# Cross stage: the order of VectorE's work within a tile, and the place of a clear on GpSimd

**Trace summary.** The page is one execution under the profiler, slowest core; times in us unless marked ns, Lnnn a source line. Parts: engine busy times, 40 slices in busy tenths (PEclk is TensorE's granted clock), DMA queues, the critical chain, the costliest instruction groups (busy, mean ns, idle before and its releaser), DMA issues. The chain is left out here.

```text
span 2464.1 us, 32224 instructions
## 1 busy us (share of the span) xinstructions
PE 2206.2 (90%) x9915; PEld 1712.9 (70%) x10029; DVE 1762.5 (72%) x2067; ACT 1253.8 (51%) x1592; POOL 547.8 (22%) x527
## 2 busy tenths in 40 slices
PE   5899997988986699999999999999999999999950
PEld 3666675866775577777777777777777777777730
DVE  3156735643465578798899797899988787977768
ACT  3133334213331456576677565676666556655543
POOL 1000002311024213123232141224322131211125
PEclk9999998997997799999999999999999999999975
DMA  4410004004321678798799697899988687966658
GB/s 116 77 35 18 26 22 137 1 5 148 128 105 52 224 274 320 253 362 308 287 357 363 222 370 260 324 370 357 358 300 291 228 310 262 343 219 224 227 218 321
DMA packets 257947, 543.19 MB, mean 220 GB/s; under 512 B 38860, under 2 KB 59060, under 8 KB 256866
## 3 DMA queue, kind: packets, MB, share of 16 engines
q1 hardware_dynamic: 229192, 506.17, 57.7%
q0 software_dynamic: 21040, 35.51, 3.9%
q10 hardware_dynamic: 7658, 0.75, 0.2%
HBM read 519.78 MB, written 41.80 MB: 228 GB/s over the span
## 5 line engine op out<-in xcount | busy, mean ns | idle before, releaser
L2105 DVE TENSOR_TENSOR w_rest<-raw_piece,w_rounded 128x2048 fp32r<-128x2048 f32 x414 | 929.4, 2286 | 106.6 <-ACT w_rounded L2022 106.4
L2022 ACT ACTIVATE w_rounded<-raw_piece 128x2048 fp32r<-128x2048 f32 x414 | 771.8, 1917 | 67.1 <-issue 37.8
L1889 PE MATMUL ex_h<-w_rounded,uT 128*128 128x512 f32 x1088 | 442.1, 406 | 3.3 <-issue 3.3
L1891 PE MATMUL ex_h<-w_rounded,uT 128*128 128x512 f32 x1088 | 429.8, 395 | 0.0
L1890 PE MATMUL ex_h<-w_rest,uT 128*128 128x512 f32 x1088 | 429.7, 395 | 0.0
L1839 POOL TENSOR_TENSOR spare<-spare 128x1 f32<-128x1 f32 x69 | 104.9, 1521 | 966.0 <-DVE y_rows L2185 527.8
L1889 PE MATMUL ex_y<-w_rounded,actT 128*128 128x512 f32 x544 | 232.7, 428 | 11.6 <-DVE actT L2143 11.6
L1889 PEld LDWEIGHTS ex_h<-w_rounded,uT 128*128 128x128 f32 x1088 | 206.1, 189 | 47.3 <-issue 3.6
L1891 PEld LDWEIGHTS ex_h<-w_rounded,uT 128*128 128x128 f32 x1088 | 205.5, 189 | 45.2
L1890 PEld LDWEIGHTS ex_h<-w_rest,uT 128*128 128x128 f32 x1088 | 205.4, 189 | 44.6
L1890 PE MATMUL ex_y<-w_rest,actT 128*128 128x512 f32 x544 | 214.9, 395 | 0.0
(11 more groups left out here) (348 smaller groups left out, 3649.2 us busy)
## 6 DMA issues: line engine op xcount, KB each, us to landing
raw_piece<-in_w SPq DMA_DIRECT2D x414, 1024.0 KB, 6.4
expert_rows<-expert_y_dram SPq DMA_DIRECT2D x8, 2048.0 KB, 10.4
w_in_raw<-in_w_in SPq DMA_DIRECT2D x14, 512.0 KB, 3.6
h_dram<-h_rows SPq DMA_DIRECT2D x8, 512.0 KB, 2.6
moe_rows_dram<-moe_rows SPq DMA_DIRECT2D x8, 512.0 KB, 2.7
h_tile<-h_dram SPq DMA_DIRECT2D x8, 512.0 KB, 11.5
out_rows<-result SPq DMA_DIRECT2D x8, 512.0 KB, 9.2
x_rows<-in_x SPq DMA_DIRECT2D x3, 1024.0 KB, 8.4
```

The source lines that it names most:

```text
L1889: pe.matmul(ps, lhsT[0], rhs[0], start=start, stop=False)
L1891: return pe.matmul(ps, lhsT[1], rhs[0], start=False, stop=False)
L2022: act.activation(w_hi[place_ % AHEAD][:, :], raw[place_][:, :], ACT.Copy).then_inc(s["hi"], 1)
L2105: dve.tensor_tensor(w_lo[q][:, :], raw[q][:, :], w_hi[q % AHEAD][:, :].bitcast(F32), ALU.subtract).then_inc(s["lo"], 1)
```

**Old kernel.**

| what | before |
|---|---|
| median of 3 runs | 2459.52 us |
| the profiled execution: its own time, its span | 2465.73 us, 2464.1 us |
| PE busy over the span | 2206.2 us (90%) |
| DVE, ACT, POOL busy | 1762.5, 1253.8, 547.8 us |
| PE, start of two successive out-projections | 703.72 us, 718.88 us |
| DVE `enter` in this step, first start to last end | 716.65 to 717.98 us |
| ACT `ox_rounded`, in this step | starts at 717.50 us, takes 0.60 us |
| ACT `moe_rows_t`, in this step | starts at 719.79 us, takes 1.10 us |
| PE router logits (L1466), in this step | start at 724.48 us |
| POOL clear of `gathered` (L1201) | starts at 787.5 us, takes 1.818 us |

**Reference program.**

```python
def cross_attention(u, m, w_q, w_kv, w_o):
    q = (u @ w_q).reshape(b, l, CROSS_HEADS, CROSS_HEAD_DIM)
    k, v = jnp.split(m @ w_kv, 2, axis=-1)
    s = jnp.einsum("blhd,bmhd->bhlm", q, k).astype(jnp.float32) * (CROSS_HEAD_DIM ** -0.5)
    p = jax.nn.softmax(s, axis=-1).astype(v.dtype)
    o = jnp.einsum("bhlm,bmhd->blhd", p, v).reshape(b, l, CROSS_WIDTH)
    return o @ w_o
...
    h = h + cross_attention(rmsnorm(h, g_cross[i]), rmsnorm(mem, g_mem[i]), ...)
...
    logits = xt @ w_router + b_router          # xt = rmsnorm(h, g_ffn)
    top_vals, top_idx = lax.top_k(logits, TOP_K)
    gates = jax.nn.softmax(top_vals.astype(jnp.float32), axis=-1)
```

**Change tried.** VectorE's list within a step gets another order. The copy of its half of the turned probabilities moves from the end of the step to the place right behind the choice, ahead of the norming of the rows and the gates. The maxima move from the head of the step to the place behind the heads' rest. GpSimd's clear moves from the end of its loop to tile 1's turn in it, behind the same wait. No instruction is added or dropped.

```diff
@@ gpsimd
             for t in range(NT):
                 pool.wait_ge(s["ss2"], t + 1)
                 rstd_of(pool, norm_c, rstd_2(t), mean_2(t), 1, s["rstd2_ms"], s["rstd2"], t + 1)
+                if t == 1:
+                    pool.wait_ge(s["p"], len(groups))
+                    pool.memset(ahead.got[:, :, :], 0.0).then_inc(s["got_clear"], 1)
                 if t >= 2:
                     enter(t - 2)
             enter(NT - 2)
-            pool.wait_ge(s["p"], len(groups))
-            pool.memset(ahead.got[:, :, :], 0.0).then_inc(s["got_clear"], 1)
             enter(NT - 1)
@@ vector
             for t in range(2, NT + 3):
-                if t < NT:
-                    maxima(t)
                 if t >= 3:
                     enter(t - 3)
                 if t - 1 < NT:
                     heads_rest(t - 1)
                 if t < NT:
+                    maxima(t)
                     probs(t)
                 if t - 1 < NT:
                     residual(t - 1)
                 if t - 2 < NT:
                     choose(t - 2)
+                if t < NT:
+                    probs_out(t)
                 if t - 1 < NT:
                     expert_rows(t - 1)
                 if t - 2 < NT:
                     gates_out(t - 2)
-                if t < NT:
-                    probs_out(t)
```

**Estimate beforehand.** The prediction took one loop to bound the cross stage's steps, with PE waiting before heads and projection. 5.5 us for five steps, 1.5 to 3 for the last and nothing for the clear made about 7.7 us: 2451.8 us, between 2447.5 and 2456.5.

**Effect.** Change in run time: -0.52%.

The changed kernel takes 2446.53 us (median of 7 runs, 2443.80 to 2452.98) against 2459.77 us for the kernel before (7 runs, 2458.33 to 2462.67). The ratio is 0.9948, with a 95% interval of 0.9936 to 0.9960. That is 13.2 us less by the medians, where 7.7 us were forecast. The profiled execution took 2449.50 us, its span is 2447.8 us.

The account below looks back on a forecast made before the run.

Parts of the forecast that it names:

- the later maxima cost nothing: Cross stage: maxima start about 2.3 us later against the projection; turned rows had some 3.6 us to spare, so nothing waits.
- The feared loss of a microsecond a step beyond the gain: Cross stage, six steps: later maxima push turned rows past PE's need, ending near 2465 us; slower by over 0.2%: chance 0.03.
- 1.1 us for each step: Cross-stage loop: heads start some 1.45 us earlier, VectorE reaches their rest near 717.05 instead of 718.13 us; projection gains about 1.1.
- VectorE's 717.05 us: Cross-stage step: time VectorE reaches the heads' rest after rows, gates and slots, instead of 718.13 us.
- 1.5 to 3 us: Last tile's step: gain where PE waits 1.97 us and runs heads in 3.75 instead of 2.02 us at the lower clock.
- the clear brings nothing: Moved GpSimd clear: no gain, as GpSimd still waited 2.9 us for the last slots behind it; idle at tile 1 anyway.
- 5.5 us for five steps: Cross-stage loop: five of the six copies, of tiles 2 to 7, gain 1.1 us each, the last tile counted apart.

**Why the gain was larger than predicted.**

**The main cause of the measured outcome** is the new order of VectorE's list between the expert choice and the heads' rest (the last part of the split heads, which the projection waits for): its copy of the turned probabilities comes earlier and its maxima later, and both moves are needed. The order alone, with the clear left at its old place, took 2446.09 us, ratio 0.9950, where the full change has 0.9948. The copy moved without the maxima gave 0.9988, the maxima without the copy 1.0000 (the clear moved in both). The reason is a pair of branches that met at the heads' rest 0.12 us apart. In the kernel before, VectorE ended the slots at 717.98 us, and the other branch (copy, PE's heads, ScalarE's rounding) was done at 718.10 us. Moving the copy alone shortens only the second branch: the rest then waited for VectorE, with PE idle for 1.81 us before the projection, where it had been idle for 1.61 us before the heads and 0.54 us before the projection. Moving the maxima alone shortens only the first: the rest then waited 1.53 us for ScalarE, and the step stayed at 15.16 us. With both, a step at the higher clock fell from 15.16 to 13.61 us, and the two branches end at 716.43 and 716.42 us.

**That the later maxima cost nothing was right.** In the changed kernel they start at 717.05 us, the scaled probabilities end at 721.98 us, and PE turns them from 724.47 us on; the steps at the higher clock are 13.61 to 13.62 us long. The feared loss of a microsecond a step beyond the gain did not come. One size on the way was off: against the projection the maxima start 3.5 us later, not 2.3. The 2.3 us are what ScalarE's turned rows lost: they had 3.6 us to spare before the router's logits and now have 1.3 us (721.48 and 722.76 us).

**The step that failed first: 1.1 us for each step.** The mechanism (an earlier copy starts the heads earlier, and VectorE's list limits what the projection gains of it) was right as far as it went, the term was mis-sized: it measured 1.55 us. The prediction had ScalarE's branch 1.45 us earlier and VectorE's 1.1 us, so that VectorE alone would set the step. Measured from the mask's cast, ScalarE's rounded heads came 1.54 us earlier, VectorE's slots 1.41 us (they had been 0.12 us ahead of the heads), and the rest, which needs both, 1.55 us.

The prediction doesn't write out how it came to VectorE's 717.05 us. From its 713.85 us for the copy's end, the durations of rows, reciprocal, gates and slots set one behind the other (1.28, 0.16, 0.23 and 1.33 us) end at 716.85 us, and with gaps between them near 717.05. Its own 1.53 us from the rows to the copy, which is a distance from start to start, with the slots' 1.33 us would have ended at 716.71 us. For VectorE starts the next operation before the last has ended. In the changed kernel the copy lasts 0.68 us and its successor starts 0.60 us behind its start; the mask's cast lasts 0.18 us and the copy starts 0.09 us behind it. From start to start the list is: cast to copy 0.09, copy to rows 0.60, rows to reciprocal 1.19, to gates 0.20, to ranks 0.13, to the heads' rest 1.35, together 3.56 us. Before it was 5.11 us. Of the difference, 1.39 us are the maxima with the small product behind them (715.26 to 716.65 us in the kernel before) and 0.14 us the shorter wait between the slots and the rest. Up to the slots' cast, distances within 0.02 us of these stood in the trace of before. The Trainium skill says in "VectorE: DVE Perf Modes", section "The DRAIN you can't avoid", that a next operation that isn't held starts before the earlier one's pipe is empty. The trace agrees with it, by 0.60 us against a duration of 0.68 us.

**The second miss: the lower clock stood in two steps, not in one.** The prediction gave the last tile 1.5 to 3 us and left the others at full speed. In the kernel before, the heads of an earlier tile had also run in 3.63 instead of 2.02 us, after 1.97 us of idle PE, and that step took 17.21 us. After the change both are at 2.02 us, and these two steps gave 3.24 and 3.54 us instead of 1.55. With the copy of the last tile alone put back to the end of its step, the wait was 1.97 us again, the heads took 3.43 us, the step was 3.0 us longer and the kernel took 2449.87 us. So the shorter wait can pay twice, once as time and once as clock. It is no sure thing: with VectorE's order changed and the clear left at its place the last heads ran in 3.42 us although PE had waited only 0.42 us directly before them. And with the copy moved and the maxima not, the heads ran in 2.02 us but the lower clock came in behind the 1.81 us of idle time before the projection: that step took 16.50 us where its like took 14.88.

**The third miss: "the clear brings nothing" behind the loop.** The prediction looked only at GpSimd's own time, with 2.9 us to spare before the last slots. But GpSimd's clear of the gathered rows' place, which stood before that wait, held VectorE on the way to those slots. The timeline of the kernel before:

```profile
786.83 2.52 DVE L1615 CAST top_index<-top_index 128x4 f32<-128x4 uint32 x1
...
787.50 1.82 POOL L1201 MEMSET gathered<- 128x2048 f32 x1
789.38 0.29 DVE L1617 TENSOR_TENSOR chosen<-iota_e,top_index 128x128 f32<-128x128 f32 x1
```

The cast of four columns took 0.17 to 0.24 us in other tiles and 2.52 us here, ending as the clear ended. Moving the clear shortened the way from the last residual to the first gather by 2.8 us in the changed kernel and by 2.4 us when nothing else was moved; making it twice lengthened it by 1.2 us. At tile 1 GpSimd is idle, as was said, but VectorE is not: there the clear held a product of four columns, which took 1.62 us, and the step grew by 1.15 us (14.69 us against 13.54 us with the clear left at the end). By the traces of the two kernels with the new order, then, the clear's new place is worth some 1.7 us of the 14.7 in the cross stage. No times show it: moved alone it gave a ratio of 0.9994 (0.9983 to 1.0005), and in that trace the lower clock in the clear's step took back what was left. So the zero in the forecast agrees with the times, but not for its reason.

**The sum.** Forecast were 5.5 us for five steps, 1.5 to 3 for the last and none behind the loop. The two traces show 8.3, 3.5 and 2.8 us, and 0.1 us in the first step. The 8.3 us are five times 1.55, plus 1.7 for the clock of the earlier tile, less 1.15 for the clear. The cross stage's 14.7 us of the profiled pair stand against 13.2 us in the medians of the timed runs; what makes that rest is not shown. How often the lower clock comes in may be part of it, as the mean granted clock of the unchanged kernel went from 0.951 to 0.959 over 29 runs that took 2454 to 2466 us.

**What to carry to other kernels.**

Where two branches end at the same instruction almost together (here 0.12 us apart), read both back before an order is changed: one move alone shifts the wait to another place, and only the pair of moves shows the gain. Cost a list of one engine by its distances from start to start in the trace, not by durations plus gaps; here the distances give the 1.55 us a step that were measured, where 1.1 were forecast. When a wait moves, ask where the clock falls next. An idle engine is a safe place for a piece of work only if its neighbour isn't held by it: look for small operations whose duration jumps while the other engine works.

**What the runs showed of the hardware.**

**A clear on GpSimd holds some small VectorE operations up to its end.** While a clear of 128x2048 elements (1.80 to 1.82 us) ran, a cast of 4 columns took 2.52 instead of 0.17 us in the three kernels that had it at the loop's end, and a product of 4 columns by a constant 1.61 or 1.62 instead of 0.16 us in the five that had it at tile 1 and beside the second of two clears. Each ended within 0.04 us of the clear's end. An operation of 128x128 elements with two inputs, recorded from the clear's start on, kept its 0.29 us. The Trainium skill has it in "SBUF — State Buffer", section "Who interferes with whom": copies, casts and products with a scalar can take a pair of ports that VectorE shares with GpSimd, and the one that comes second is blocked for the whole instruction. Where the clear stands at tile 1 the trace agrees: the clear is recorded 0.2 us before the product, and the product lasts to the clear's end. It is less plain at the loop's end: in the kernel before, the cast is recorded from 786.83 us and the clear from 787.50 us. GpSimd was then issuing an indirect transfer, from 786.54 to 787.50 us, and its spans are rough; whether the cast was held by that already stays open.

**TensorE's clock is not told by the last wait alone.** Where the copy stood at the end of the step, the heads after 1.52 to 1.61 us of idle PE ran in 2.02 us, and those after 1.87 to 1.97 us took longer, 2.74 to 3.75 us, in every case read. The granted clock was 0.50 from 762.9 to 768.1 us in the kernel before, which is the lower level of 1.2 GHz. But after 0.40 to 0.42 us of idle time directly before them the last heads ran in 2.02 us in the changed kernel, in 3.42 us with VectorE's new order and the clear at its old place, and in 3.35 us with the copy moved and the maxima not. In that last kernel 1.81 us of idle time before the projection was followed by the lower clock in two steps (17.59 and 16.50 us) and not in the three others. What set that difference was not found.
